# Writing a state-space scan's output straight into channel layout, with two chunks of the next product run inside the scan

**Trace summary.** How to read it: one execution, slowest core, us unless ns; L and a number is a source line. 1 busy time by engine, 2 the same in 40 slices (tenths; PEclk the granted TensorE clock), 3 DMA queues, 4 the chain that set the end, 5 groups by cost and what they waited for, 6 DMA issues and landing times.

```text
span 1845.3 us, 23853 instructions
## 1 busy us (share of the span) xinstructions
PE 1687.2 (91%) x8968; PEld 1337.7 (72%) x8968; DVE 1084.8 (59%) x1651; ACT 706.6 (38%) x1065; POOL 53.0 (3%) x92
## 2 busy tenths in 40 slices
PE   5955897999999989999989999999989999898996
PEld 3754676888888767777567888888777777665785
DVE  8999667666566674555446553455664564646443
ACT  4312324333233333444434332233436664544331
POOL 1000010000000000000000000000000000000000
PEclk9977998999999989999998999999989999999998
DMA  8242464344434443433121223321321221211231
GB/s 333 81 135 60 164 219 144 138 152 142 171 125 143 139 153 139 148 103 126 61 69 69 91 81 101 114 91 65 111 75 69 69 69 49 72 52 58 69 103 46
DMA packets 54589, 202.86 MB, mean 110 GB/s; under 512 B 9440, under 2 KB 18016, under 8 KB 40944
## 3 DMA queue, kind: packets, MB, share of 16 engines
q1 hardware_dynamic: 42800, 159.21, 25.5%
q0 software_dynamic: 11712, 42.60, 6.9%
HBM read 194.81 MB, written 6.32 MB: 109 GB/s over the span
## 4 chain that ended last, share of the span: by engine, by line
PE 72%; DVE 11%; issue 6%; ACT 5%; DMA 5%; SPq 1%; DVEq 0%; ACTq 0%; POOLq 0%
PE ps L473 22%; PE ps L475 21%; PE ps L474 21%; ACT w_hi L882 3%; DMA adaw<-in_ada_w 3%; DVE w_lo L1320 2%; PE ps L564 2%; PE ps L573 2%; PE ps L585 2%; DMA raw<-in_weights 1%; DVE t L1721 1%; ACT pw L985 1%; DVE t L1726 1%; DVE t L1714 1%; DVE X L1727 0%
## 5 line engine op out<-in xcount | busy, mean ns | idle before, releaser
L473 PE MATMUL ps<-xn_hi,w_lo 128*128 128x512 f32 x1264 | 510.8, 404 | 24.4 <-DVE w_lo L1320 10.2
L474 PE MATMUL ps<-xn_lo,w_hi 128*128 128x512 f32 x1264 | 498.5, 394 | 0.0
L475 PE MATMUL ps<-xn_hi,w_hi 128*128 128x512 f32 x1264 | 498.3, 394 | 0.0
L1320 DVE TENSOR_TENSOR w_lo<-raw,w_hi 128x2048 fp32r<-128x2048 f32 (+1 forms) x145 | 311.8, 2151 | 223.4 <-ACT w_hi L882 223.2
L882 ACT ACTIVATE w_hi<-raw 128x2048 fp32r<-128x2048 f32 (+1 forms) x145 | 260.1, 1794 | 135.9 <-PE ps L475 133.4
L473 PEld LDWEIGHTS ps<-xn_hi,w_lo 128*128 128x128 f32 x1264 | 241.3, 191 | 83.0 <-issue 19.7
L475 PEld LDWEIGHTS ps<-xn_hi,w_hi 128*128 128x128 f32 x1264 | 240.8, 191 | 51.9
L474 PEld LDWEIGHTS ps<-xn_lo,w_hi 128*128 128x128 f32 x1264 | 241.8, 191 | 46.8
L473 PE MATMUL ps<-act_hi,w_lo 128*128 128x512 f32 x352 | 139.7, 397 | 2.3 <-DVE w_lo L1320 2.3
L475 PE MATMUL ps<-act_hi,w_hi 128*128 128x512 f32 x352 | 139.2, 396 | 0.0
L474 PE MATMUL ps<-act_lo,w_hi 128*128 128x512 f32 x352 | 139.2, 396 | 0.0
(11 more groups left out here) (363 smaller groups left out, 2366.4 us busy)
## 6 DMA issues: line engine op xcount, KB each, us to landing
raw<-in_weights SPq DMA_DIRECT2D x97, 1024.0 KB, 4.9
adaw<-in_ada_w POOLq DMA_DIRECT2D x80, 512.0 KB, 4.6
raw<-in_weights SPq DMA_DIRECT2D x16, 768.0 KB, 4.3
raw<-in_weights SPq DMA_DIRECT2D x16, 640.0 KB, 3.9
ada<-in_ada_k SPq DMA_DIRECT2D x8, 1024.0 KB, 17.9
fbias<-f_dram SPq DMA_DIRECT2D x16, 256.0 KB, 3.7
raw<-in_weights SPq DMA_DIRECT2D x8, 512.0 KB, 3.5
h<-in_xT SPq DMA_DIRECT2D x1, 2048.0 KB, 10.6
```

Source lines behind the costliest of these rows:

```text
L473: pe.matmul(bank, lo_w, hi_x, start=start, stop=False)
L474: pe.matmul(bank, hi_w, lo_x, start=False, stop=False)
L475: return pe.matmul(bank, hi_w, hi_x, start=False, stop=stop)
L1320: V.tensor_tensor(w_lo[:, b, 0:words], raw[:, b, 0:words], f32(w_hi[:, b, 0:words]), ALU.subtract).then_inc(split_lo, 1)
```

**Timings so far.**

| what | before |
|---|---|
| median of 3 runs | 1843.31 us |
| the profiled execution's own time | 1846.94 us |
| its span | 1845.3 us |
| TensorE (PE) busy | 1687.2 us (91%) |
| DVE busy | 1084.8 us (59%) |
| ACT busy | 706.6 us (38%) |
| scan, 100.5 to 187.4 us: PE busy, DVE busy | 49.17, 84.23 us |
| from the scan to the last output tile, 187.4 to 202.5 us: PE, DVE | 14.27, 4.47 us |
| s5_glu (rest), s5_out and norm, 202.5 to 300 us: PE, DVE | 83.85, 70.19 us |
| one weight split on DVE (L1320), mean of 145 | 2151 ns |

**Computes.**

```python
def s5_mixer(h, w_in, lam_re, lam_im, log_dt, b_re, b_im, c_re, c_im, d_skip, w_glu, w_out):
    u = h @ w_in
    ug = u.reshape(Bsz, S, S5_GROUPS, S5_GROUP)
    ...
        bu_re = jnp.einsum('blgc,gpc->blgp', u_c, bb_re)
        bu_im = jnp.einsum('blgc,gpc->blgp', u_c, bb_im)
        ...
        _, _, hs_re, hs_im = lax.associative_scan(combine, (a_re, a_im, bu_re, bu_im), axis=1)
        y = jnp.einsum('blgp,gcp->blgc', hs_re, cr) - jnp.einsum('blgp,gcp->blgc', hs_im, ci)
    ...
    y = y + d_skip.astype(f32) * u.astype(f32)
    y = jax.nn.gelu(y)
    y = y * jax.nn.sigmoid(y @ w_glu.astype(f32))
    return (y @ w_out.astype(f32)).astype(h.dtype)
```

**Modification.** The output of a tile is written in channel layout at once. Four column groups of 32 (`ps[32*g:32*g+32]`) take the four group pairs, with output matrices padded by zeros (Mtz for the products inside a block, CLz for the states). Each of the four time offsets j is a product of its own, so a tile has 16 products with Mtz and 64 with CLz, where it had 8 with Mt and 16 with CL. The cosine part XC and the sine part XS of the states are no longer added on DVE: both are multiplied by the output matrix and PSUM adds them. The gelu reads PSUM, and y_dram is gone. Mtz is filled by 40 small transfers (10 issued by SyncE, 30 by GpSimd) where Mt had 16; the transfer of c and then ACT's first gelu stand behind all of them. The columns of w_in are permuted so that a tile's input comes back with one transfer. s5_glu's chunks 0 and 1 are multiplied piece by piece inside the scan loop, and both are split ahead of it or in its first tile; the first ada slabs are asked for behind the scan, since their place now holds t1 and t2.

```diff
-    CL, Mt, Bm = at("CL", 0, [P, 2, GP, 5, CG]), at("Mt", 20, [P, GP, 64]), at("Bm", 28, [P, 2, GP, ST])
+    CL, CLz, Bm = at("CL", 0, [P, 2, GP, 5, CG]), at("CLz", 20, [P, 2, 2, 4, TC, 2, CG]), at("Bm", 28, [P, 2, GP, ST])
+    Mtz = [put(f"Mtz{i}", a, [P, GP // 2, TC, 2 * CG]) for i, a in enumerate((raw_at, xn_at + 24576))]
...
+    t1, t2 = put("t1", ada_at, [P, 2, 4, NCK]), put("t2", ada_at + 4096, [P, 2, 4, NCK])
+    XC, XS = put("XC", sq_at, [P, 2, 4, NCK]), put("XS", nt_at + 4096, [P, 2, 4, NCK])
...
-    u_dram = nc.dram_tensor("u_dram", [D, S], F32).ap()
-    y_dram = nc.dram_tensor("y_dram", [DT, 2, CG, TC, S], F32).ap()
+    u_dram = nc.dram_tensor("u_dram", [DT, 2, TC, 4 * CG, NCK], F32).ap()
...
+    def load_mt(eng, i, q, j, d):
+        p = q * 64 + j * CG
+        eng.dma_start(Mtz[i][p:p + CG, :, j + d, q * CG:(q + 1) * CG], Kt[i][q * CG:(q + 1) * CG, :, d]).then_inc(mt_in[i] if i or q else mt_sp, 16)
...
-            sp.dma_start(u_dram[n * 256:(n + 1) * 256, :].rearrange("(m p) t -> p m t", p=P), (nt, hn)[n % 2][:]).then_inc(u_saved[n], 16)
+            for r in range(2):
+                for q in range(2):
+                    src = (nt, hn)[n % 2][q * 64:(q + 1) * 64, r].rearrange("x (j k) -> x j k", j=TC)
+                    sp.dma_start(u_dram[2 * n + r, q].rearrange("j x k -> x j k"), src).then_inc(u_saved[n], 16)
...
         def load_u(m):
-            src = u_dram[m * P:(m + 1) * P, :].rearrange("(g q c) (j k) -> q j c g k", q=2, c=CG, j=TC)
-            for q in range(2):
-                for j in range(TC):
-                    p = q * 64 + j * CG
-                    sp.dma_start(U[p:p + CG, 4 * m:4 * m + 4], src[q, j]).then_inc(u_in[m], 16)
+            sp.wait_ge(u_saved[m // 2], 64)
+            sp.dma_start(U[:, 4 * m:4 * m + 4], u_dram[m].rearrange("q j (c g) k -> (q j c) g k", g=4)).then_inc(u_in[m], 16)
...
+        upto("s5_glu", 2)
+        save_u(2)
+        sp.wait_ge(mt_clear, 1)
         sp.wait_ge(kt_sum, 2)
...
+        for j in range(TC):
+            for d in range(TC - j):
+                load_mt(sp, 0, 0, j, d)
         after_layer(sp, "s5_in", done)
-        for m in range(DT):
-            if m == 6:
-                save_u(3)
-            sp.wait_ge(u_saved[m // 2], 16)
+        for m in range(6):
             load_u(m)
-        upto("s5_glu", 2)
-        for m in range(DT + 1):
-            if m < DT:
-                sp.wait_ge(y_out, m + 1)
-                for q in range(2):
-                    sp.dma_start(y_dram[m, q].rearrange("c j f -> j c f"), nt[q * 64:(q + 1) * 64, m % 2]).then_inc(y_saved[m % 2], 16)
-            if m:
-                sp.wait_ge(y_saved[(m - 1) % 2], 32 * ((m - 1) // 2 + 1))
-                for g in range(4):
-                    src = y_dram[m - 1, :, :, :, g * NCK:(g + 1) * NCK].rearrange("q c j k -> (q c) j k")
-                    sp.dma_start(yT[g * 32:(g + 1) * 32, m - 1].rearrange("p (j k) -> p j k", j=TC), src).then_inc(y_in[m - 1], 16)
+        save_u(3)
+        for m in (6, 7):
+            load_u(m)
+        sp.wait_ge(mt_used, 4)
...
-        pool.wait_ge(bz_clear, 1)
-        pool.wait_ge(cl_step, 3)
-        nc.gpsimd.tensor_copy(Bz[0:64, :, :, 0], BW[0:64, :, :, TC - 1]).then_inc(bz_clear, 1)
-        pool.wait_ge(bz_clear, 2)
-        nc.gpsimd.tensor_copy(Bz[64:P, :, :, 1], BW[64:P, :, :, TC - 1]).then_inc(bz_ready, 1)
...
-        nc.gpsimd.memset(Mt[:], 0.0).then_inc(mt_clear, 1)
-        pool.wait_ge(mt_in, 256)
+        nc.gpsimd.memset(CLz[:], 0.0).then_inc(clz_clear, 1)
+        for i in range(2):
+            if i:
+                after_layer(pool, "s5_in", done)
+            else:
+                pool.wait_ge(split_lo, FIRST["s5_glu"] + 1)
+            nc.gpsimd.memset(Mtz[i][:], 0.0).then_inc(mt_clear, 1)
+            pool.wait_ge(mt_clear, i + 1)
+            pool.wait_ge(kt_sum, 2)
+            for q in range(2):
+                for j in range(TC):
+                    for d in range(TC - j):
+                        if i or q:
+                            load_mt(pool, i, q, j, d)
+        for i in range(2):
+            pool.wait_ge(mt_in[i], 320 if i else 160)
         pool.dma_start(cvec[:], c.to_broadcast([P, D])).then_inc(in_c, 16)
-        pool.wait_ge(rot_ready, 1)
+        pool.wait_ge(xs_ready, DT)
         for b in range(2):
...
-        for n in range(4, 8):
-            turn_input(n)
...
         product("s5_in", 0, 0, xn_hi, xn_lo, (xl, XTILE["mix0"]))
-        product("s5_in", 0, 1, xn_hi, xn_lo)
+        product("s5_in", 0, 1, xn_hi, xn_lo, None, at_steps((3, 6, 9, 12), lambda n: turn_input(4 + n)))
...
-        after_layer(pe, "s5_in")
         pe.wait_ge(turned_out, 8)
-        pe.wait_ge(mt_in, 256)
-        def from_input(q):
-            if q >= 2:
-                pe.wait_ge(x_used, q - 1)
...
+        pe.wait_ge(kt_out, 1)
+        def states_in(m):
+            if m:
+                pe.wait_ge(x_used, m)
+            pe.wait_ge(u_in[m], 16)
             for ri in range(2):
                 for g in range(4):
                     for p in (slice(0, 64), slice(64, P)):
-                        mm = pe.matmul(ps[p, q % 2 * 2 + ri, g * P:(g + 1) * P], Bm[p, ri, 4 * q + g], U[p, 4 * q + g], start=True, stop=True)
+                        mm = pe.matmul(ps[p, 4 + ri, g * P:(g + 1) * P], Bm[p, ri, 4 * m + g], U[p, 4 * m + g], start=True, stop=True)
...
-        def from_states(q):
-            pe.wait_ge(x_ready, q + 1)
...
+        def own_chunk(m):
+            if m >= 2:
+                pe.wait_ge(g_done, m - 1)
+            pe.wait_ge(mt_in[m // 4], 320 if m >= 4 else 160)
+            pe.wait_ge(mt_sp, 160)
+            for j in range(TC):
+                for g in range(4):
+                    mm = pe.matmul(ps[32 * g:32 * g + 32, 6 + m % 2, j * P:(j + 1) * P], Mtz[m // 4][:, m % 4 * 4 + g, j], U[:, 4 * m + g],
+                                   start=j == 0, stop=False, skip_group_check=True)
+            mm.then_inc(mt_used, 1)
+        def from_states(m):
+            pe.wait_ge(clz_ready, m + 1)
+            for x, ready in ((XC, xc_ready), (XS, xs_ready)):
+                pe.wait_ge(ready, m + 1)
+                for j in range(TC):
                     for ri in range(2):
-                        mm = pe.matmul(ps[p, 4 + q % 4, g * P + 1:(g + 1) * P], CL[p, ri, 4 * q + g, 1:5].rearrange("p d c -> p (d c)"),
-                                       X[p, q % 2, ri, g, 0:NCK - 1], start=False, stop=ri == 1, skip_group_check=True)
+                        for g in range(4):
+                            mm = pe.matmul(ps[32 * g:32 * g + 32, 6 + m % 2, j * P + 1:(j + 1) * P], CLz[:, m % 2, ri, g, j].rearrange("p q c -> p (q c)"),
+                                           x[:, ri, g, 0:NCK - 1], start=False, stop=x is XS and ri == 1, skip_group_check=True)
             mm.then_inc(y_done, 1)
-        for q in range(DT + 2):
-            if q < DT:
-                from_input(q)
-            if q >= 2:
-                from_states(q - 2)
-        pe.wait_ge(x_used, DT)
-        layer("s5_glu", xn_hi, xn_lo, (gl_done, 0))
+        def glu_part(i, k):
+            n = FIRST["s5_glu"] + i
+            product("s5_glu", n // 2, n % 2, xn_hi, xn_lo, (gl_done, 0), None, (k, k + 1))
+        states_in(0)
+        for m in range(DT):
+            if m:
+                from_states(m - 1)
+            if m + 1 < DT:
+                states_in(m + 1)
+            own_chunk(m)
+            if m >= 2:
+                glu_part(0, m - 2)
+            if m >= 3:
+                glu_part(1, m - 3)
+        from_states(DT - 1)
+        glu_part(0, 6)
+        glu_part(1, 5)
+        glu_part(0, 7)
+        glu_part(1, 6)
+        glu_part(1, 7)
+        for i in (2, 3):
+            n = FIRST["s5_glu"] + i
...
         ins.then_inc(kt_out, 1)
-        act.wait_ge(u_saved[0], 16)
+        act.wait_ge(u_saved[0], 64)
         input_out(1, 0, 2)
         split(2, 0)
-        act.wait_ge(u_saved[1], 16)
+        act.wait_ge(u_saved[1], 64)
         input_out(1, 1, 3)
+        split(2, 1)
...
+        act.wait_ge(clz_clear, 1)
+        act.wait_ge(cl_step, 3 * TC + 3)
+        for m in range(2):
+            output_table(m)
         act.wait_ge(in_c, 16)
         A(cvec[:], cvec[:], ACT.Silu).then_inc(c_ready, 1)
-        act.wait_ge(u_saved[2], 16)
-        def y_tile(m):
+        act.preload_act_table(ACT.Gelu_apprx_tanh)
+        for m in range(DT):
             act.wait_ge(y_done, m + 1)
-            if m >= 2:
-                act.wait_ge(y_saved[m % 2], 32 * (m // 2))
-            A(nt[:, m % 2], ps[:, 4 + m % 4], ACT.Copy).then_inc(y_out, 1)
-        def gelu_tile(m):
-            act.wait_ge(y_in[m], 64)
-            A(g32[:, m], yT[:, m], ACT.Gelu_apprx_tanh).then_inc(g_done, 1)
+            A(g32[:, m], ps[:, 6 + m % 2], ACT.Gelu_apprx_tanh).then_inc(g_done, 1)
             act.wait_ge(g_done, m + 1)
             A(xn_hi[:, m], g32[:, m], ACT.Copy).then_inc(gh_done, 1)
```

(189 more changed lines are left out.)

**Forecast.** VectorE was taken to bound the scan, busy 84.23 of 86.90 us. Gains of 3 + 9 + 2.2, about 14 us, less 2 us for two risks, gave 1831 us, range 1818 to 1847.

**Outcome.** New time over old: 0.997, so close to no change.

The changed kernel takes 1839.35 us, the median of 11 runs (1835.6 to 1843.23), beside 1844.66 us of the kernel before, also 11 runs (1842.68 to 1846.91). The ratio is 0.997, 95% interval 0.9961 to 0.9978: faster by 5.3 us, where 12 us were forecast (1831 us beside the 1843.3 us known then).

A forecast was written before the change was run, and what follows sets the result against it.

The forecast's parts named there:

- a slightly later start: Ahead of the scan: a start somewhat later than before, already netted in the scan's gain of about 3 us.
- The three gains that were added up: Scan net of its start 3 us, first ada step sooner 9, one weight split off the ada chain 2.2; about 14.
- The tile: In the scan: one full product and two half-size sums replaced by three shorter instructions, 10.18 to 9.7 us a tile.
- First ada step 9 us closer to the scan's end: Behind the scan: gelu reads PSUM, not DRAM, so the first ada step comes some 10 us after scan's end, not 19.6.
- The two gate chunks: Behind the scan: over 20 us of TensorE work moved out, mostly not gained, since ada steps wait for transfers of about 6 us.
- The split that leaves the chain: Behind the scan: all 24 ada steps still follow one another; only one weight split leaves their chain, worth 2.2 us.
- What was feared: In the scan: TensorE clock near 0.74 or lower, or small transfers beyond the second tile; scan 20 us longer, 1850; slower 0.14.
- these two risks: In the scan: TensorE's tile work, 9 to 11 us, may become the limit; first gelu waits for 30 GpSimd transfers; 2 us off.

**Why the prediction was wrong.**

The direction was right and the size was not: 12 us were forecast (1831 us beside 1843.3), 5.3 were measured.

**Main cause.** Of the change's gains inside and just behind the scan, 7.7 and 7.6 us, most was lost again before the scan, which begins at 115.06 us instead of 104.00 in the profiled execution (112.8 to 113.4 in three other runs with the same order on TensorE up to there); and the TensorE work that it takes out of the stage behind the scan is hidden by a chain of DMA transfers. The second is shown in full: with the slabs of that chain cut to a sixteenth in both kernels, the change is worth 17.5 us (1837.38 against 1819.92) instead of 5.3. Of the first, one part is shown: with the turn products (the products with the identity that turn the input matrices) put back ahead of the input product, the stretch from the first input product to the scan fell from 70.1 to 64.2 us, where the kernel before takes 60.0. The kernel then took 1835.9 us, 2.4 to 3.4 us less, since the input product began 2.7 us later for it. The other 4.2 us of the stretch are read from the trace.

**The scan's start: the step that failed.** The prediction allowed for "a slightly later start", under 1 us, and for the scan and its start together a gain of 3 us. They lost 3.4: the scan ended at 190.7 instead of 187.4 us (188.5 to 189.1 in the three other runs, still a loss of 1.1 to 1.7). The forecast looked at the end of the scan and its tail, and passed over the parts of the diff ahead of it. Four turn products moved from a place where TensorE waited for its input into the middle of the input product, where it had no gap: 4 x 1.08 us, in the chain, and the product behind each took 0.43 us instead of 0.23. The split of the first gate chunk moved from the scan into the preparation of the rotation tables, behind the end of TensorE's third input chunk, so DVE's long table steps now hang on TensorE's delay too. The start moved by 0.9 us (the input product itself, which scatters: it began 1 us earlier than before in the three other runs) + 5.9 (turn products) + 4.2 (wait and split), 11.1 us by the rows themselves. DVE's longest idle time in that stretch, 7.2 us for a part of the third input chunk, was not the cause: with ACT's order changed so that it fell to 0.19 us the kernel took 1838.3 us, and DVE waited 2.8 us longer at the next split on the chain. The three gains that were added up, 3 + 9 + 2.2 us, came out as -3.4 + 7.6 + 0.8, so 6.4 of the 9.2 us missing lie in this step.

**The tile.** 9.7 us were forecast and 9.33 measured. The removed and added instructions were counted rightly, but by their own durations. From start to start the three that went took 2.65 us, idle gaps included, where 2.53 were counted, and the three that came take 0.60 us each, not 0.69, since neighbours overlap in the trace. The scan itself gained 7.7 us.

**Behind the scan.** First ada step 9 us closer to the scan's end was forecast, 7.6 measured (12.0 us instead of 19.6). What is left are DVE's waits for the last gelu, 4.2 us, and for the high part of the next weight chunk, 4.35 us, which ACT began at 198.56, after 3.07 us of waiting for TensorE's gate products.

**The two gate chunks.** That most of TensorE's saved work would not be gained, because three ada steps a chunk wait for slabs on two buffers, was forecast and holds: from the first ada step to the end of the last it takes 88.9 us after 89.7, while TensorE's busy time there fell from 81.7 to 74.0 us. The split that leaves the chain was to bring 2.2 us; the whole stretch gave 0.8, but it scatters as much from run to run (88.9 us here, 89.0 with the turn products put back, 86.7 with ACT's order changed), so one profile does not decide this term. With the second gate chunk taken out of the scan again the kernel took 1837.2 us, beside 1839.35, so that part of the change brings nothing by itself. The Trainium skill, "DMA: Bandwidth & Descriptors", section "Anatomy of one DMA", gives each transfer issued by GpSimd a fixed cost of about 2 us on top of the time for its bytes. By its fit a 512 KB slab would take an estimated 3.2 us; the trace agrees that one transfer is long beside its use, but shows more, 4.62 to 7.17 us for the slabs on the chain, with 1.22 us of DVE work on each (chain of waits of the changed kernel):

```profile
237.08 4.62 DMA adaw<-in_ada_w
...
283.27 7.17 DMA adaw<-in_ada_w
```

**What was feared.** TensorE did not become slow: in the scan its granted clock rose from 0.74 to 0.94, with 66.5 us of busy time in 75.7, 8.3 us a tile where 9 to 11 were estimated. In the chain of waits of the changed kernel (start, duration, what; two instructions a product) one tile reads:

```profile
164.21 3.60 PE ps L731 x128
167.82 1.89 PE ps L708 x32
169.71 1.01 PE ps L719 x32
```

The 64 products of 127 columns in four column groups (L731) cost 3.60 us, 56 ns each; the 16 products in 64 x 64 quarters (L708) cost 1.89 us, 118 ns each. The Trainium skill, "TensorEngine Tiling (Array Packing)", section "When to Use Tiling", gives a weight of 32 columns four places side by side and one of 64 columns two. The trace agrees: the products with 32 columns cost half of those with 64, which here lie in only two of the four quarters. The 30 small transfers of GpSimd held nothing either: it issued 20 of them in 11.08 us, the transfer of c followed at 118.67, and ACT then waited 1.72 us for TensorE ahead of its first gelu, not for them:

```profile
104.41 11.08 POOL L307 DMA_DIRECT2D Mtz<-Kt  x20 [0.30 <-POOL Mtz L446]
...
118.67 0.57 POOL L456 DMA_DIRECT2D cvec<-in_c  x1 [3.19 <-DMA Mtz<-Kt]
...
126.55 0.60 ACT L1163 ACTIVATE rot<-ps 128x512 f32<-128x512 f32 x1 [1.72 <-PE ps L731]
```

The 2 us taken off for these two risks were not needed.

**What to carry to other kernels.**

Read a large diff from the front: every line moved in program order ahead of the stage that the change is about is a term of the sum, and work put "between" other work is free only where that engine had a gap. Before forecasting what saved work is worth, find the second bound of the stage that it leaves, here a two-buffer chain of transfers; cutting those transfers short in both kernels shows in two runs what the change would be worth without it. The longest wait is not the cause if the engine meets a later release on the chain anyway: follow the chain, not the list of waits.

**What the runs showed of the hardware.**

The granted clock rose with the work. In the kernel before TensorE was busy for 49 of 87 us of the scan, at a clock of 0.74; after, for 66.5 of 75.7 us, at 0.94. The same 16 quarter-size products took 3.52 us in the scan's second call, behind an idle time of 7.8 us, and 1.96 us from the third on (timeline of TensorE, changed kernel):

```profile
117.47 3.52 PE L708 MATMUL ps<-U,Bm 64*64 64x128 f32 x32 [7.80 <-DVE t L1763]
...
128.39 1.96 PE L708 MATMUL ps<-U,Bm 64*64 64x128 f32 x32 [1.90 <-DVE t L1763]
```

The ratio, 1.8, is near the factor of two between the clock's two levels, 1.2 and 2.4 GHz: the granted clock was 0.53 over the first of these calls and 1.00 over the second. In the kernel before, where TensorE idled 3.4 to 4.9 us for DVE in each of these tiles, the same products took 2.44 to 2.97 us in the fifth to seventh call (1.92 and 1.96 in the second and the fourth):

```profile
129.76 2.44 PE L711 MATMUL ps<-U,Bm 64*64 64x128 f32 x32
...
138.97 2.95 PE L711 MATMUL ps<-U,Bm 64*64 64x128 f32 x32
```

So with more work on TensorE the work that was there ran faster, and a product's duration in a stage where TensorE idles is no measure of it in a stage where it does not.
